# Loading the modulation weights by halves of the rows instead of halves of the columns

## The chip, the cores and the metric

The kernel runs on one core of a Trainium2 chip. The metric is the time of one execution in device microseconds (us). A core has a matrix engine (TensorE, PE in the profile), a vector engine (VectorE, DVE), a scalar engine (ScalarE, ACT), GpSimd (POOL) and a sync engine (SP) that here only issues DMAs. The DMAs of all of them run on the core's 16 DMA engines. On-chip memory (SBUF) has 128 partitions; a tile's row lies in one partition.

## What is computed

One layer of a diffusion trunk for 512 latent tokens and 128 context tokens of width 2048, all in fp32. Each sub-layer is modulated by six vectors of 2048 values, which come from the conditioning vectors:

```python
def modulation(cvec, w_mod, b_mod):
    m = jax.nn.silu(cvec) @ w_mod + b_mod          # w_mod: (2048, 6 * 2048)
    return m[..., None, :]

def trunk_layer(x, mod, lp, layer_idx, h0, ctx_k, ctx_v, rope):
    sh1, sc1, g1, sh2, sc2, g2 = jnp.split(mod, 6, axis=-1)
    h = rmsnorm(x, lp['g_pre1']) * (1 + sc1) + sh1
    t, k, v, h_fin = token_mixer(h, lp, layer_idx, h0, ctx_k, ctx_v, rope)
    x = x + g1 * rmsnorm(t, lp['g_post1'])
    h = rmsnorm(x, lp['g_pre2']) * (1 + sc2) + sh2
    f = expert_choice_ffn(h, lp['w_router'], lp['w_e_gate'], lp['w_e_up'], lp['w_e_down'])
    return x + g2 * rmsnorm(f, lp['g_post2']), k, v, h_fin
```

The token mixer starts with `h @ w_in`, so it needs `sh1` and `sc1`, the first two groups of 2048 columns of `m`. It goes on with a gated recurrence, differential attention and an output projection; after it come 16 experts of three matrices each.

## The kernel before

Every fp32 weight is used as a sum of two parts: ScalarE copies a loaded tile to `w_hi` (L339), VectorE computes `w_lo` = raw - `w_hi` (L348), and TensorE multiplies with both. A tile that is loaded is a block of 128 partitions x 2048 values (8 KB a partition, 1 MB in all).

The stages follow one another in one written-out order on every engine. First comes the modulation stage, which this case is about: for the groups g = 0 (`sh1`) and g = 1 (`sc1`), 16 blocks each of `w_mod` are loaded (block k holds rows 128k to 128k+127, columns 2048g to 2048g+2047; a row of `w_mod` in HBM is 48 KB long), split and multiplied by the four columns of `c_hl` (L385, L386). The raw tile has NRAW = 4 slots, `w_hi` and `w_lo` have two. In this stage a split is done in two halves of the columns (`fine=True`), so that TensorE can start on the first half while the second is split; but the split of a block starts only when `raw_loaded` has the full count INC = 32, that is when both DMAs of the block have landed.

All loads of weights go through SP's queue in a fixed order. `load` (L432 to L436) waits until the block that held the slot before has been split (`lo_ready`) and then issues two DMAs, each of which adds 16 to `raw_loaded`. Behind the 32 blocks of `w_mod` stand, in the same queue, the blocks of `w_in` for the values projection and all later weights.

During group 0 ScalarE issues the loads of the tokens, five of 1 MB (`x_in`, L800 and L802), after blocks 4, 6, 8, 10 and 12. GpSimd writes zeros to the buffer for the experts' sum (`d_f`, L594, five stores of 1 MB). During group 1 TensorE also turns the five token tiles (`turn_x`, L1739) after blocks 2, 5, 8, 11 and 14, ScalarE squares them (L775) and both copy the results out of PSUM.

When group 1 is done its row is copied out (`m_row`, L1165 and L808) and turned (L1727), the scale `A1` is computed (L1154), the tokens are scaled and split (L790, L793, L1159), and the values projection starts on TensorE (L419 to L421, first at 138.6 us). From there on the in-projection, the heads, the output projection and the experts follow. Modulation groups 2 to 5 are computed later, beside the in-projection, on VectorE (L1261), from `mod_raw`, which one DMA of 1 MB a block fills (L471); the change leaves those loads alone.

Of the kernel before, what the change touches and what calls it, by code (L numbers as in the profile page):

```python
# [22 lines left out]
P = 128  # L23
D = 2048
# [7 lines left out]
NH, HD = 8, 64  # L32
# [13 lines left out]
NRAW = 4  # L46
# [56 lines left out]
def trunk(nc, a, out_ctx, out_lat, out_k, out_v, out_state):  # L103
    ctx = ExitStack()
    with ctx:
# [3 lines left out]
        def at(name, shape, dt, offset):  # L109
            size = int(np.prod(shape[1:])) * 4  # L110
            assert offset % 32 == 0 and offset + size <= nc.sbuf_usable_end, (name, offset, size)
            return nc.alloc_sbuf_tensor_at(name, shape, dt, offset=offset)
# [15 lines left out]
        raw = at("raw", [P, NRAW, D], F32, raw_at)  # L128
# [179 lines left out]
        for name, (early, _) in LATER.items():  # L308
            S[name] = S[early]
# [18 lines left out]
        def half_of(p):  # L328
            return slice(p * 1024, (p + 1) * 1024)
# [101 lines left out]
        def _(sp):  # L431
            def load(quad, j, parts):  # L432

                sp.wait_ge(lo_ready, 2 * (quad * NRAW + j + 1))
                for dst, src in parts:
                    sp.dma_start(dst, src).then_inc(raw_loaded[j], INC // 2)  # L436

            w_mod, w_in = a["w_mod"][0], a["w_in"][0]
            with sp.Fori(0, 2) as g:
                for k in range(KT):  # L440
                    load(Q_MOD + g * 4 + k // NRAW, k % NRAW,
                         [(raw[:, k % NRAW, half_of(p)], w_mod[k * P:(k + 1) * P, bass.ds(g * D + p * 1024, 1024)])
                          for p in range(2)])

            def wide(w, j, kq, c0):

# [111 lines left out]
        def _(pool):  # L558
# [60 lines left out]
            def load_head(h):  # L619

                pool.dma_start(C["xr"][:], d_proj[bass.ds(h * P, P), :]).then_inc(S["xr_loaded"], 16)
                for i, w in enumerate(("lru_wr", "lru_wi")):
                    pool.dma_start(C["lru_w"][:, i::2, :], a[w][0].rearrange("d b i j -> (b i) d j")[bass.ds(h * P, P)]
                                   ).then_inc(S["lruw_loaded"], 16)
                turns = (("k", "k_turn", 24, "k_loaded"), ("q_in", "q_turn", 16, "q_loaded"))
                for name, _, n, ready in turns:
                    pool.dma_start(C[name][:], d_proj[bass.ds((h + n) * P, P), :]).then_inc(S[ready], 16)
                pool.dma_start(C["k_past"][:], heads(a["cache_k"][0, 0])[:, bass.ds(h * P, P)]
                               ).then_inc(S["kp_loaded"], 16)
                pool.wait_ge(S["m_stored"], 4 * 16)  # L630
                plain()
                for _, turned, n, ready in turns:
                    for r in range(0, P, HD // 2):
                        pool.dma_start(C[turned][r:r + HD // 2, :],
                                       d_proj[bass.ds((h + n) * P + (r ^ (HD // 2)), HD // 2), 0:N_LAT]).then_inc(S[ready], 16)
                pool.dma_start(C["gr"][:], d_proj[bass.ds((h + 8) * P, P), :]).then_inc(S["gr_loaded"], 16)
# [1484 lines left out]
```

## Time and profile before

| | |
|---|---|
| time, median of 3 runs | 3055.2 us (3054.51 to 3056.34) |
| profiled execution, its own time | 3056.34 us |
| span of the profiled execution | 3054.8 us |
| busy: PE, PEld, DVE, ACT, POOL | 94%, 75%, 70%, 51%, 9% of the span |
| bytes moved by DMA | 758.17 MB, mean 248 GB/s |
| mean granted TensorE clock | 0.973 |

The span is divided into stages with different limits, so the shares of the whole span say little about one of them. The views of a stage are asked for with a window, in us from the start of the span. The DMA share of a window is the busy time of the 16 DMA engines over 16 times its length; it can come out a little over 1 because packets that overlap an edge are counted with the window in which they start.

### The profile page before, as it was taken

The page shows a single profiled execution, that of the slowest core. Times are in us where ns is not written, and L with a number is a line of the kernel's source. Part 1 is how long each engine was busy: PE and PEld are TensorE (multiplying, and loading weights), DVE is VectorE, ACT ScalarE, POOL GpSimd, SP SyncE. Part 2 cuts the span into 40 slices and gives each one's busy share as a digit, 9 for nine tenths or more (in the row PEclk, how much of TensorE's full clock was granted, in tenths as well). Part 3 has the DMA queues.
Part 4 walks back from the last instruction along what each step waited for, and adds up shares of the span by engine and source line. Part 5 has one row for each costly group of instructions (what it writes and reads, how often), then busy time and mean ns, then how long its engine had stood idle before and what let it go on. Part 6 is the DMA issues. An engine that isn't in the chain of part 4 may idle for free.

```text
span 3054.8 us, 42269 instructions
## 1 busy us (share of the span) xinstructions
PE 2882.4 (94%) x15607; PEld 2304.1 (75%) x15607; DVE 2141.5 (70%) x1836; ACT 1544.1 (51%) x1469; POOL 289.8 (9%) x349
## 2 busy tenths in 40 slices
PE   5899999999999999989999995999999999999993
PEld 1589999998788888879997774666666666666662
DVE  4737797795566666653344457888888888888886
ACT  4931212213455555542233343777777777777773
POOL 1000000002111111100000000011000000111100
PEclk8999999999999999999999997999999999999997
DMA  9737686683333333344433564899999999999995
GB/s 387 275 92 261 206 273 220 207 286 114 116 115 115 115 115 115 115 150 126 121 111 137 196 231 174 347 372 389 379 389 378 395 386 382 387 379 381 381 393 218
DMA packets 292998, 758.17 MB, mean 248 GB/s; under 512 B 20328, under 2 KB 184736, under 8 KB 228144
## 3 DMA queue, kind: packets, MB, share of 16 engines
q1 hardware_dynamic: 266768, 638.80, 57.5%
q0 software_dynamic: 23680, 102.59, 10.3%
q10 hardware_dynamic: 2480, 15.84, 1.3%
q8 instruction: 44, 0.72, 0.1%
q14 instruction: 26, 0.21, 0.0%
HBM read 700.94 MB, written 56.22 MB: 248 GB/s over the span
## 4 chain that ended last, share of the span: by engine, by line
PE 81%; DVE 9%; DMA 5%; issue 3%; ACT 2%; DVEq 0%; POOL 0%; SPq 0%; POOLq 0%; ACTq 0%
PE ps L419 15%; PE ps L420 14%; PE ps L421 14%; PE ps L1814 8%; PE ps L1816 7%; PE ps L1815 7%; DVE mod_acc L1261 4%; PE ps L1948 2%; PE ps L1950 2%; PE ps L1949 2%; PE ps L1727 2%; DMA raw<-in_w_mod 2%; DVE w_lo L348 1%; PE ps L1877 1%; PE ps L1899 1%
## 5 line engine op out<-in xcount | busy, mean ns | idle before, releaser
L373 DVE TENSOR_TENSOR we_lo<-raw,we_hi 128x2048 fp32r<-128x2048 f32 x384 | 876.4, 2290 | 138.9 <-ACT we_hi L368 137.9
L368 ACT ACTIVATE we_hi<-raw 128x2048 fp32r<-128x2048 f32 x384 | 736.5, 1919 | 287.6 <-PE ps L421 287.6
L1814 PE MATMUL ps<-hi,w_lo 128*128 128x320 f32 x2048 | 647.2, 316 | 9.4 <-DVE w_lo L348 5.1
L1816 PE MATMUL ps<-hi,w_hi 128*128 128x320 f32 x2048 | 634.2, 310 | 0.0
L1815 PE MATMUL ps<-lo,w_hi 128*128 128x320 f32 x2048 | 634.0, 310 | 0.0
L348 DVE TENSOR_TENSOR w_lo<-raw,w_hi 128x2048 fp32r<-128x2048 f32 (+1 forms) x184 | 349.8, 1918 | 254.9 <-ACT w_hi L339 248.7
L339 ACT ACTIVATE w_hi<-raw 128x2048 fp32r<-128x2048 f32 (+1 forms) x184 | 292.5, 1610 | 281.5 <-PE ps L421 156.2
L1814 PEld LDWEIGHTS ps<-hi,w_lo 128*128 128x128 f32 x2048 | 385.8, 188 | 28.2 <-issue 14.9
L419 PE MATMUL ps<-we_hi,xs_lo 128*80 128x512 f32 x1024 | 402.2, 393 | 2.2 <-DVE xs_lo L1658 2.2
L420 PE MATMUL ps<-we_lo,xs_hi 128*80 128x512 f32 x1024 | 402.7, 393 | 0.0
L421 PE MATMUL ps<-we_hi,xs_hi 128*80 128x512 f32 x1024 | 400.1, 391 | 0.0
L1815 PEld LDWEIGHTS ps<-lo,w_hi 128*128 128x128 f32 x2048 | 385.9, 188 | 1.4
L1816 PEld LDWEIGHTS ps<-hi,w_hi 128*128 128x128 f32 x2048 | 385.5, 188 | 0.0
L1261 DVE SCALAR_TENSOR_TENSOR mod_acc<-mod_raw,sc,mod_acc 128x2048 f32<-128x2048 f32 x120 | 276.7, 2347 | 3.6
L419 PEld LDWEIGHTS ps<-we_hi,xs_lo 128*80 128x80 f32 x1024 | 151.6, 148 | 87.2 <-issue 2.8
L421 PEld LDWEIGHTS ps<-we_hi,xs_hi 128*80 128x80 f32 x1024 | 151.6, 148 | 84.2 <-issue 0.5
L420 PEld LDWEIGHTS ps<-we_lo,xs_hi 128*80 128x80 f32 x1024 | 151.7, 148 | 82.3 <-issue 0.4
L419 PE MATMUL ps<-we_hi,hid_lo 128*80 128x512 f32 x512 | 202.3, 395 | 0.5 <-DVE hid_lo L1678 0.4
L421 PE MATMUL ps<-we_hi,hid_hi 128*80 128x512 f32 x512 | 200.7, 392 | 0.0
L420 PE MATMUL ps<-we_lo,hid_hi 128*80 128x512 f32 x512 | 200.5, 392 | 0.0
L1948 PE MATMUL ps<-hi,w_lo 128*128 128x320 f32 x512 | 160.9, 314 | 14.7 <-DVE lo L1448 9.6
L1949 PE MATMUL ps<-lo,w_hi 128*128 128x320 f32 x512 | 159.6, 312 | 0.0
(339 smaller groups left out, 3704.5 us busy)
## 6 DMA issues: line engine op xcount, KB each, us to landing
raw<-in_w_e_gate SPq DMA_DIRECT2D x128, 1024.0 KB, 7.2
raw<-in_w_e_up SPq DMA_DIRECT2D x128, 1024.0 KB, 6.9
raw<-in_w_e_down SPq DMA_DIRECT2D x128, 1024.0 KB, 12.0
raw<-in_w_in SPq DMA_DIRECT2D x144, 512.0 KB, 5.1
mod_raw<-in_w_mod SPq DMA_DIRECT2D x64, 1024.0 KB, 5.1
raw<-in_w_mod SPq DMA_DIRECT2D x64, 512.0 KB, 7.7
raw<-in_w_o SPq DMA_DIRECT2D x64, 512.0 KB, 4.7
d_proj<-stage POOLq DMA_DIRECT2D x32, 320.0 KB, 3.3
```

What stands on the lines that cost most here:

```text
L339: act.activation(w_hi[:, j % NHL, s], raw[:, j, s], ACT.Copy).then_inc(hi_ready, 1 if fine else 2)
L348: dve.tensor_tensor(w_lo[:, j % NHL, s], raw[:, j, s], w_hi[:, j % NHL, s].bitcast(F32), ALU.subtract).then_inc(lo_ready, 1 if fine else 2)
L368: act.activation(we_hi[:, k % NEH, :], raw_slot(k), ACT.Copy).then_inc(hi_ready, 2)
L373: TTn(we_lo[:, k % NEH, :], raw_slot(k), we_hi[:, k % NEH, :].bitcast(F32), ALU.subtract).then_inc(lo_ready, 2)
L419: pe.matmul(out, s_lo, m_hi, start=start, stop=False)
L420: pe.matmul(out, s_hi, m_lo, start=False, stop=False)
L421: return pe.matmul(out, s_hi, m_hi, start=False, stop=stop)
L1261: last = STT(mod_acc[:, v, :], w, c, mod_acc[:, v, :], ALU.mult, ALU.add)
L1814: pe.matmul(out, wl, hi[:, k, ms], start=(k % 16 == 0), stop=False)
L1815: pe.matmul(out, wh, lo[:, k, ms], start=False, stop=False)
L1816: last = pe.matmul(out, wh, hi[:, k, ms], start=False, stop=(k == KT - 1))
L1948: pe.matmul(out, wl, hi[:, k, ms], start=(k % 8 == 0), stop=False)
```

## The change

In the modulation stage a block of `w_mod` is still loaded by two DMAs of 512 KB. Before, each brought 1024 of the 2048 columns for all 128 partitions (128 rows of 4 KB). Now each brings all 2048 columns for 64 partitions: the first DMA fills partitions 0 to 63, the second partitions 64 to 127 (64 rows of 8 KB each). `HD` is 64. Slots, semaphores, counts, waits and the order of the queue stay as they were, and so does what every other engine does.

```diff
             with sp.Fori(0, 2) as g:
                 for k in range(KT):
                     load(Q_MOD + g * 4 + k // NRAW, k % NRAW,
-                         [(raw[:, k % NRAW, half_of(p)], w_mod[k * P:(k + 1) * P, bass.ds(g * D + p * 1024, 1024)])
-                          for p in range(2)])
+                         [(raw[r:r + HD, k % NRAW, :], w_mod[k * P + r:k * P + r + HD, bass.ds(g * D, D)]) for r in (0, HD)])
```

## Rows read from the trace of the kernel before

**Rows 1.** The page: the span in 40 equal slices (76.4 us each).
```profile
PE   5899999999999999989999995999999999999993
DMA  9737686683333333344433564899999999999995
GB/s 387 275 92 261 206 273 220 207 286 114 116 115 115 115 115 115 115 150 126 121 111 137 196 231 174 347 372 389 379 389 378 395 386 382 387 379 381 381 393 218
```

**Rows 2.** Windows of the modulation stage: busy us and counts, PEclk, DMA share, GB/s.
```profile
10.00:30.00 20.00, 10.04 (x33) 3.16 (x33) 9.72 (x9) 9.71 (x12) 2.66 (x5) 1.00 1.01 402
30.00:50.00 20.00, 13.37 (x40) 3.50 (x40) 11.80 (x10) 9.72 (x11) 0.00 (x0) 0.75 1.02 412
50.00:70.00 20.00, 11.16 (x36) 2.87 (x37) 11.81 (x11) 10.38 (x12) 0.00 (x0) 0.85 1.03 414
70.00:85.00 15.00, 12.79 (x54) 4.02 (x52) 10.55 (x9) 10.79 (x11) 0.00 (x0) 0.86 1.00 398
105.00:115.00 10.00, 10.00 (x61) 5.87 (x59) 9.01 (x11) 9.62 (x12) 0.00 (x0) 1.00 0.95 338
```

**Rows 3.** The chain of waits, 0 to 175 us, in order: start, us, what.
```profile
2.30 5.33 DMA raw<-in_w_mod
...
18.36 15.99 DMA raw<-in_w_mod
...
53.39 12.92 DMA raw<-in_w_mod
...
100.55 3.57 PE ps L1739 x32
...
133.12 1.13 DVE m_row L1165
...
138.60 0.76 PE ps L419
```

**Rows 4.** DMA issues from 0 to 200 us: count, KB each, median us to landing.
```profile
raw<-in_w_mod SPq DMA_DIRECT2D x64, 512.0 KB, 7.7
...
d_f<-zero POOLq DMA_DIRECT2D x5, 1024.0 KB, 10.5
x_in<-in_x_sample ACTq DMA_DIRECT2D x4, 1024.0 KB, 8.0
...
x_in<-in_x_prompt ACTq DMA_DIRECT2D x1, 1024.0 KB, 8.6
```

**Rows 5.** DMA queues, 66 to 78 us: packets, MB, share of 16 engines' time.
```profile
q1 hardware_dynamic: 1065, 3.88, 81.1%
```

**Rows 6.** DMA, 2078 to 2090 us, expert stage, weights alone.
```profile
DMA packets 699, 5.07 MB, mean 423 GB/s; under 512 B 80, under 2 KB 80, under 8 KB 80
...
q1 hardware_dynamic: 699, 5.07, 101.5%
```

**Rows 7.** DMA, 2071 to 2077 us, expert stage, a gather into `xs` beside the weights.
```profile
DMA packets 236, 1.69 MB, mean 281 GB/s; under 512 B 30, under 2 KB 30, under 8 KB 30
...
q1 hardware_dynamic: 142, 1.03, 61.3%
q0 software_dynamic: 94, 0.66, 41.8%
```

**Rows 8.** DMA queue of GpSimd, 1868 to 1872 us: a store of 128 partitions.
```profile
q0 software_dynamic: 128, 0.92, 55.9%
```

**Rows 9.** ScalarE's splits of a block in the modulation stage, and VectorE's.
```profile
79.11 2.01 ACT L339 ACTIVATE w_hi<-raw 128x1024 fp32r<-128x1024 f32 x2 [0.60 <-DMA raw<-in_w_mod]
...
124.62 2.36 DVE L348 TENSOR_TENSOR w_lo<-raw,w_hi 128x1024 fp32r<-128x1024 f32 x2 [0.70 <-ACT w_hi L339]
```

## The prediction

> **What bounds the kernel now.** I read the page's 40 slices first, to see where loads could matter at all [rows 1]. In most slices PE is at 9 tenths; the first is an exception, with PE at 5 and DMA at 9. The change touches only loads of that slice and the start of the next. Then I asked for windows of the stage [rows 2]: from 10 to 85 us the 16 DMA engines are busy all the time (share 1.00 to 1.03) at 398 to 414 GB/s, while PE, DVE and ACT are busy about half of it, and up to 85% towards its end. From 105 to 115 us PE is busy 10.00 of 10.00 us and DMA falls to 0.95 at 338 GB/s: TensorE is the limit there, because the turning of the tokens (3.57 us every three blocks) is added. The chain of waits says the same in order of time: long pieces of "DMA raw<-in_w_mod" up to 79 us, then PE, and the first matmul of the values projection at 138.60 us [rows 3]. What follows is the rest of the kernel, in which nothing waits for a fixed moment: whatever that first matmul is late by, the end is late by.
>
> So the question is whether the stream of w_mod gets faster or slower. A few us faster would bring little, since PE takes over as the limit at about 87 us. Much slower makes the whole stage DMA bound.
>
> **The change part by part.** Computation, waits and slots are the same. The stage issues 64 DMAs of 512 KB as before [rows 4], 33.55 MB. A block needed both DMAs before and needs both now, so no consumer gains or loses by the new cut itself. Only two things change: the size of a row and the set of partitions that one DMA writes.
>
> *The size of a row.* From 66 to 78 us SP's queue moved 3.88 MB, which is 947 rows of 4 KB, in 81.1% of 16 x 12 us = 155.7 us of engine time [rows 5]: 164 ns a row. With 8 KB rows, 5.07 MB or 619 rows took 101.5% of 192 us = 194.9 us [rows 6]: 315 ns a row. Two short rows cost 328 ns, one long row 315, so the gain is 13 ns per 8 KB, and with 128 such rows on 16 engines 0.10 us a block. For the roughly 20 blocks that pass while DMA is the limit this is 2 us, for all 32 it is 3.3. It is the whole gain that the rows offer.
>
> *The set of partitions.* No direct load in this trace fills exactly one half of the partitions with long rows. The nearest row is the experts' gather, 80 rows of 8 KB to partitions 0 to 79, so 64 of its 80 rows go to the lower half. Beside it the total falls to 281 GB/s [rows 7], from 423 a few us later [rows 6], and the engines do not idle: shares of 61.3% and 41.8% make 103%. The 1.69 MB are 206 rows in 1.031 x 96 = 99.0 us of engine time, 480 ns a row instead of 315. Taken apart, the gather's 80 rows took 501 ns each, and the 126 rows of weights beside them, an ordinary load of all partitions, 467 ns. Is it GpSimd's queue? A store from all 128 partitions in the same queue took 0.559 x 64 us = 35.8 us for its 112 long rows, 319 ns each [rows 8]. So neither the queue nor the length of a row explains it. What is left is where the rows go, or that a gather's rows are picked one by one; I take the first as more likely, since the plain load beside it slowed down too.
>
> If a half of the partitions can take in only half of the full rate, then during the first DMA of a block 16 engines push into a path made for 8 of them, and the same during the second. Each 8 KB row then holds its engine for 2 x 315 = 630 ns. There are 4096 such rows (64 DMAs x 64), 256 an engine if they are spread evenly, so the stream takes 256 x 0.630 = 161.3 us. The engines take each queue in order, so all are in a first DMA together and then in a second together, unless they drift apart.
>
> Here a rule of the Trainium skill bears on the row. "SBUF — State Buffer", section "Door 1: The DMA port swizzle", says that partitions 0 to 63 reach only 8 of the 16 ports by which DMA enters SBUF and 64 to 127 the other 8; it gives 196 GB/s for 1 MiB into 64 partitions against 328 into 128, and its neighbouring section says that two DMAs at once, one to each half, bring only 6% more. By that the 33.55 MB take 33.55 / 0.208 = 161 us as an estimate from the page, where the undisturbed rows here would make it 256 x 0.315 = 81 us; the fall to 281 GB/s beside the gather speaks for the page.
>
> *Both bounds of that cost.* Below: 630 ns falls back to 315 if first and second DMAs overlap perfectly. Between: at the 480 ns of the gather's window it is 256 x 0.480 = 123 us. Above: in that window the lower half took 64 + 63 rows, 1.04 MB in 6 us, 173 GB/s, and at that rate the stream takes 194 us. I take 161, since in this change every row is of the crowded kind, and in the gather's window less than two thirds were.
>
> *What else the engines carry.* The tokens and the zeros are ten transfers of 1 MB [rows 4], 80 rows of 8 KB an engine, 80 x 0.315 = 25.2 us if they add fully. When one engine does such a row its neighbour has the crowded path to itself, so some of it is free. Between 0 and 25.2 I take half, 12.6 us.
>
> *The tail.* After the last block has landed: two halves of w_hi, 2.0 us, and the rest of w_lo, 1.2 us [rows 9], the last matmuls, some 1.5 us, and from m_row to the first values matmul 138.60 - 133.12 = 5.5 us [rows 3]; together 10 us. The turning, the squares and the copies, which set the pace at the end of the stage before, now lie inside the waits for blocks that come every 5 us, and cost nothing. Without that cover the turning would be 5 x 3.6 = 18 us. The first values blocks stand behind w_mod in the queue, but four slots of 1 MB come in within the 10 us of the tail.
>
> **The sum.** First packets at 2.3 us [rows 3], + 161.3 + 12.6 + 10 = 186.2 us for the first values matmul, against 138.6: 47.6 us later. On the profiled execution's own time, 3056.3, that is 3103.9. The median shown is 1.1 lower, so I predict 3103.
>
> **The rivals.**
> 1. *Both halves fill each other's gaps; nothing is lost.* Up to four blocks, eight DMAs, may be in flight, and their landing takes 7.7 us on the median against 2.5 us for a block's bytes, so engines have room to drift until half of them write below while the others write above. Against it: engines that get ahead run dry and have to wait for the next block, which is issued only after the slowest engine has landed its share, and start it together again. The stream then gains the 0.10 us a block: 3053, within 0.2% of now (6 us, about what a measurement of this kernel can tell from no change). That this stage's gather slowdown came from picking single rows leads to the same number. This is the case on the other side; it decides as soon as a row stays under about 420 ns, (138.6 + 6 - 2.3 - 25.2 - 10) / 256. Chance 0.17.
> 2. *Part of it.* The engines are apart some of the time, 480 ns a row: 2.3 + 123 + 25.2 + 10 = 160.5, 22 us later, 3077 (+6 to +30). For it: the rows beside the gather show just this figure; against it: that was a mixed load. Chance 0.16.
> 3. *Longer rows pay.* A gain over 6 us would need 25 ns a row on all 32 blocks or more, with PE no limit; the rows give 13. Chance 0.02.
> 4. *The forecast,* +30 to +80 us. Chance 0.65.
>
> **The numbers.** The likeliest case gives 3103; its own bounds are 2.3 + 161.3 + 0 + 10, +35, and 2.3 + 194 + 12.6 + 10, +80. The range takes in case 2 as well: 3061 to 3136, and leaves out cases 1 and 3, 0.19. Slower by over 0.2%: 0.81; same 0.17; faster 0.02.
>
> **What the profile after would show.** If right: from 10 us to about 165 us the DMA share stays near 1 but at 200 to 240 GB/s, 8 KB rows in SP's queue take near 600 ns, the chain of waits is "DMA raw<-in_w_mod" up to the end of group 1, and the first values matmul is near 186 us, with the rest of the kernel unchanged behind it. If 8 KB rows there take some 310 to 340 ns at over 400 GB/s, case 1 holds and the argument from the gather was wrong. What would spoil the sum with the mechanism right: more drift than I allow, tokens and zeros hidden entirely or adding fully, and TensorE at the lower of its two clock levels for longer at the start of the values projection, where it has idled more.

## Result and the profile after

| | before | after |
|---|---|---|
| median of 4 runs | 3055.8 us (3054.5 to 3058.8) | 3109.0 us (3104.6 to 3114.6) |
| profiled execution, own time | 3056.3 us | 3106.6 us |
| first values matmul (L419) | 138.60 us | 187.79 us |

The ratio is 1.0174, 95% interval 1.0154 to 1.0193: the change costs 47 to 59 us. 3103 was forecast, in a range of 3061 to 3136. In the profiled executions 49.2 of the 50.3 us between them arise before the first values matmul, so the place is settled at once.

The page's slices of the changed kernel (77.6 us each now), against [rows 1]:

```profile
PE   4689999999899999998999997899999999999994
...
DMA  9955866965433333325433374799999999999995
GB/s 283 237 159 163 269 218 209 287 212 186 128 115 120 119 114 116 119 79 175 128 110 133 134 267 174 302 385 382 376 381 385 385 393 378 394 378 378 390 382 226
```

The first slice had 387 GB/s before and has 283 now, with DMA just as busy; the second stays DMA bound. From the third on the pattern is that of before, shifted. The windows of the stage, answering to [rows 2] (busy us and counts, granted clock, DMA share, GB/s):

```profile
10.00:30.00 20.00, 9.92 (x33) 3.15 (x33) 9.71 (x9) 11.59 (x13) 2.65 (x5) 1.00 1.02 251
30.00:50.00 20.00, 9.03 (x24) 2.13 (x24) 7.08 (x6) 5.70 (x7) 0.00 (x0) 0.83 1.01 378
50.00:70.00 20.00, 10.73 (x24) 2.55 (x24) 7.41 (x7) 6.71 (x8) 0.00 (x0) 0.52 1.02 289
...
85.00:105.00 20.00, 7.81 (x23) 1.79 (x22) 6.84 (x6) 6.01 (x6) 0.00 (x0) 0.67 1.02 247
105.00:125.00 20.00, 14.04 (x54) 5.61 (x53) 11.58 (x16) 12.27 (x13) 0.00 (x0) 0.67 1.02 233
...
145.00:165.00 20.00, 16.04 (x79) 8.83 (x80) 13.48 (x16) 11.74 (x14) 0.00 (x0) 0.83 1.02 236
165.00:185.00 20.00, 16.09 (x100) 9.82 (x98) 13.97 (x20) 13.18 (x17) 0.00 (x0) 0.91 1.03 306
```

The share stays at 1.0 to the end of the stage, while the rate is 233 to 251 GB/s in all windows but three: 30 to 50 and 50 to 70 us, in which zeros are stored beside the loads, and the last, in which the loads of `w_in` have begun. Here is the trap in such a table: a share of 1.02 alone says "the DMA engines work at their limit" in both kernels; only the rate beside it shows that in one of them they are held up. PE, which was busy 10.00 of 10.00 us in [rows 2] from 105 us on, now waits. The stretch nearest the old rate, 30 to 50 us, comes up again below.

The queues of the changed kernel from 140 to 160 us, where the weights are alone (packets, MB, share):

```profile
DMA packets 720, 4.72 MB, mean 236 GB/s; under 512 B 144, under 2 KB 144, under 8 KB 144
...
q1 hardware_dynamic: 720, 4.72, 101.4%
```

4.72 MB are 576 rows of 8 KB in 1.014 x 320 us of engine time: 563 ns a row, against 315 in [rows 6] for rows of the same length.

The chain of waits of the changed kernel, answering to [rows 3]:

```profile
38.90 25.12 DMA raw<-in_w_mod
...
93.86 17.67 DMA raw<-in_w_mod
...
147.95 13.44 DMA raw<-in_w_mod
...
165.65 11.98 DMA raw<-in_w_in
...
182.31 1.13 DVE m_row L1164
...
187.79 0.76 PE ps L419
```

It is "DMA raw<-in_w_mod" nearly all the way, no turning of tokens stands on it, and its last wait is for a block of w_in, which the prediction had counted as hidden. What TensorE did at that time is told with the tail below.

### The profile page after: what moved, and what is told of

Same layout as the page of the kernel before. It is cut to its first block, busy times and chain, and to the rows that moved or that the text cites. A ratio compares the mean times of both kernels' runs of the same rounds, so it can differ in the third digit from the quotient of the medians.

```text
span 3105.1 us, 42269 instructions
## 1 busy us (share of the span) xinstructions
PE 2898.4 (93%) x15607; PEld 2309.1 (74%) x15607; DVE 2141.4 (69%) x1836; ACT 1544.1 (50%) x1469; POOL 291.0 (9%) x349
## 4 chain that ended last, share of the span: by engine, by line
PE 78%; DVE 9%; DMA 7%; issue 3%; ACT 2%; SPq 0%; DVEq 0%; POOL 0%; ACTq 0%; POOLq 0%
PE ps L419 14%; PE ps L420 14%; PE ps L421 14%; PE ps L1813 7%; PE ps L1815 7%; PE ps L1814 7%; DVE mod_acc L1260 3%; DMA raw<-in_w_mod 3%; PE ps L1947 2%; PE ps L1949 2%; PE ps L1948 2%; PE ps L1726 2%; DVE w_lo L348 1%; PE ps L1876 1%; PE ps L1898 1%
## 5 line engine op out<-in xcount | busy, mean ns | idle before, releaser
L419 PE MATMUL ps<-we_hi,xs_lo 128*80 128x512 f32 x1024 | 402.5, 393 | 2.2 <-DVE xs_lo L1657 2.2
L419 PEld LDWEIGHTS ps<-we_hi,xs_lo 128*80 128x80 f32 x1024 | 151.9, 148 | 87.4 <-issue 3.2
L419 PE MATMUL ps<-we_hi,hid_lo 128*80 128x512 f32 x512 | 202.4, 395 | 0.5 <-DVE hid_lo L1677 0.4
```

Of the source, the lines that this page charges most:

```text
L419: pe.matmul(out, s_lo, m_hi, start=start, stop=False)
```

## The experiments

Eleven kernels were run, each beside the kernel before on the same chip. The row times are worked out from the queue lines as above: share x 16 x window / rows.

### Is it the place, the length or the number of the rows?

Every other partition in place of a half, the same 64 rows of 8 KB a DMA:

```diff
-  [(raw[:, k % NRAW, half_of(p)], w_mod[k * P:(k + 1) * P, bass.ds(g * D + p * 1024, 1024)]) for p in range(2)]
+  [(raw[r:P:2, k % NRAW, :], w_mod[k * P + r:(k + 1) * P:2, bass.ds(g * D, D)]) for r in (0, 1)]
```

> Two DMAs of 64 rows of 8 KB a block as in the changed kernel, but the first fills the even partitions and the second the odd ones, so both reach all over SBUF. If the slowdown comes from crowding into one half of the partitions, a row takes 310 to 380 ns in SP's queue and the time is 3052 to 3065 us. If it comes from 64 rows a DMA (four an engine), or from reading rows of 8 KB at a pitch of 48 KB, nothing changes against the changed kernel: about 570 ns a row and 3100 to 3115 us.

Measured: 3059.6 us, ratio to before 1.0004 (0.9994 to 1.0013). All partitions in one DMA:

```diff
+  [(raw[:, k % NRAW, :], w_mod[k * P:(k + 1) * P, bass.ds(g * D, D)])]
...
-  sp.dma_start(dst, src).then_inc(raw_loaded[j], INC // 2)
+  sp.dma_start(dst, src).then_inc(raw_loaded[j], INC // len(parts))
```

> One DMA of 1 MB a block, 128 rows of 8 KB in all partitions. Crowding theory: 315 ns a row, the 2 us that longer rows pay, so 3052 to 3056 us, the same as before within 0.2%. If reading long rows at this pitch is what is slow: 3090 us or more.

Measured: 3056.6 us, ratio 0.9996 (0.9987 to 1.0006). SP's queue from 50 to 70 us, first with every other partition, then with one DMA:

```profile
q1 hardware_dynamic: 903, 5.92, 70.9%
```

```profile
q1 hardware_dynamic: 832, 6.05, 72.1%
```

These are 314 and 312 ns a row, as forecast for longer rows, and all queues together, with the tokens, move 423 and 424 GB/s. So neither the length of the rows, nor the 48 KB between them in HBM, nor 64 rows a DMA costs anything that the runs can tell from none. Halves with the old short rows:

```diff
+  [(raw[r:r + HD, k % NRAW, half_of(p)], w_mod[k * P + r:k * P + r + HD, bass.ds(g * D + p * 1024, 1024)])
+   for r in (0, HD) for p in range(2)]
```

(four DMAs of 256 KB a block, and the counts that wait for them doubled in this stage)

> Rows of 4 KB as in the kernel before, but each DMA of 256 KB fills only one half of the partitions (both column halves for partitions 0 to 63, then both for 64 to 127). Crowding theory: as slow as the changed kernel, 230 to 240 GB/s in the stage, 3100 to 3118 us. If the length of the rows is the cause: about 3055 us.

Measured: 3108.3 us, ratio 1.0162 (1.0145 to 1.0179). Its queue from 140 to 160 us:

```profile
q1 hardware_dynamic: 1373, 4.49, 103.5%
```

1096 rows of 4 KB at 302 ns, against 164 in [rows 5]. The half alone brings the whole loss, whatever the rows are. These three together leave the place of the rows as the cause.

A row has two places, though: in SBUF and in `w_mod`. In all of these runs partition p takes row 128k + p, so a DMA that keeps to half of the partitions also keeps to 64 neighbouring rows of HBM, and no run parts the two. What speaks for SBUF is the load of the tokens, which comes from another tensor and goes to all 128 partitions. Its queue from 66 to 78 us, in the kernel before and in the changed one:

```profile
q10 hardware_dynamic: 144, 1.05, 21.2%
```

```profile
q10 hardware_dynamic: 143, 1.05, 34.3%
```

That is 318 ns a row before and 514 beside the crowded stream. The gather of [rows 7], from yet another tensor, slowed the plain load beside it in the same way. Both support the side of SBUF; neither is a test of it.

### How long one half is filled at a time

The same four quarters of 32 partitions in two orders:

```diff
+  [(raw[r:r + 32, k % NRAW, :], w_mod[k * P + r:k * P + r + 32, bass.ds(g * D, D)]) for r in (0, 64, 32, 96)]
```

> Rows of 8 KB, each block in four DMAs of 32 partitions, in the order 0, 64, 32, 96, so that the halves take turns every two rows of an engine instead of every four. If the crowding is of the moment and engines stay together: 3095 to 3115 us, as the changed kernel. If a drift of some 1 us between engines is enough to fill both halves, part comes back: 3065 to 3095 us. If place is not the cause: as the changed kernel.

Measured: 3092.2 us, ratio 1.0123 (1.0105 to 1.0141). Then with `for r in (0, 32, 64, 96)`:

> As the four DMAs of 32 partitions of the run with the order 0, 64, 32, 96, but in the order 0, 32, 64, 96, so that the same half comes twice running. If what gave part of the time back there (3092 us) is that the halves take turns more often: this is as slow as the changed kernel, rows of 560 to 600 ns and 3100 to 3112 us. If it is only that the DMAs are smaller: 3087 to 3097 us as there.

Measured: 3109.3 us, ratio 1.0165 (1.0148 to 1.0182). The queue from 125 to 145 us, order 0, 64, 32, 96 and then order 0, 32, 64, 96:

```profile
q1 hardware_dynamic: 1064, 5.81, 101.0%
```

```profile
q1 hardware_dynamic: 852, 4.66, 102.4%
```

456 ns a row against 576, with DMAs of the same size and number. So it is crowding of the moment: if the halves take turns twice as often, 17 us come back. That the engines then get far enough apart to fill both halves at once is the natural reading, but the trace does not name the engine of a row, so it is argued, not shown.

The lower half through SP's queue and the upper through GpSimd's (each with its own semaphores; zeros stored after the stage):

```diff
+  with pool.Fori(0, 2) as g:
+      for k in range(KT):
+          pool.wait_ge(lo_ready, 2 * ((Q_MOD + g * 4 + k // NRAW) * NRAW + k % NRAW + 1))
+          pool.dma_start(raw[HD:P, k % NRAW, :], a["w_mod"][0][k * P + HD:(k + 1) * P, bass.ds(g * D, D)]
+                         ).then_inc(raw_upper[k % NRAW], 16)
```

> Rows of 8 KB and the same halves of the partitions, but the lower half of each block comes through SP's queue and the upper one through GpSimd's, with a wait on both; zeros late. If the loss needs both halves to stand one behind the other in one queue, the two queues now interleave row by row on each engine and engines get apart: rows of 310 to 400 ns and 3043 to 3065 us. If engines still meet in the same half: as the changed kernel with late zeros, about 3100 us.

Measured: 3096.8 us, ratio 1.0127 (1.0111 to 1.0142). The queues from 105 to 125 us:

```profile
q0 software_dynamic: 381, 2.48, 51.0%
q1 hardware_dynamic: 371, 2.39, 49.4%
```

539 ns a row in GpSimd's queue and 541 in SP's: still crowded. Two queues do not make the two halves flow freely side by side; the idea that engines taking turns between queues fall out of step misses in the main. Part of the loss does come back: the run to compare with is the changed kernel with late zeros (below), which has 595 ns a row and 3107.4 us, some 11 us more. "DMA: Bandwidth & Descriptors" of the Trainium skill, section "Rules for kernel authors", advises against two transfers to disjoint halves of the partitions, from one issuing engine or two, since both run on the same 16 engines and serialize. The trace agrees with the advice, at 244 GB/s. The reason given does not account for the loss here: the two halves of the columns in the kernel before share the same 16 engines too, and run at 398 to 414 GB/s [rows 2].

### The two groups apart

The new cut where `g == 0`, the old one in the other group:

> The new cut for the 16 blocks of group 0 alone. In the changed kernel the last block of group 0 is split at 111.6 us, in the kernel before at 79.1: 32.5 us later. Group 1 then runs as before, with TensorE as its limit. Theory that each group is slow by its own bytes: first values matmul at 171 us, time 3085 to 3092 us. If group 1 catches up: less than 3080 us.

> The new cut for group 1 alone, in which TensorE was the limit before at some 3.1 us a block with 341 GB/s asked of DMA. At 235 GB/s a block takes 4.46 us, so the cover is not enough: 79.1 + 16 x 4.46 + 12.7 = 163 us for the first values matmul, 25 later, 3078 to 3084 us. If TensorE's work hid it: 3055 to 3062 us. The two groups together exceed the whole change (49 us), since in each the other kernel's slack is lost once.

Measured against the kernel before: 3087.9 us, ratio 1.0094 (1.0077 to 1.0110), for group 0 alone and 3082.6, ratio 1.0082 (1.0065 to 1.0099), for group 1 alone. Their first values matmuls, from TensorE's timeline, group 0 first:

```profile
168.70 0.76 PE L419 MATMUL ps<-w_hi,lo 128*128 128x512 f32 x1 [2.86 <-DVE lo L1161]
```

```profile
163.73 0.77 PE L419 MATMUL ps<-w_hi,lo 128*128 128x512 f32 x1 [2.86 <-DVE lo L1161]
```

30.1 and 25.1 us later than before, forecast 32.5 and 25. Group 1, which TensorE limited before, is not protected by that: the crowded stream needs more than TensorE does. The two add up to 55 us where the whole change costs 49, as forecast.

### The zeros

The stores of zeros after the stage, with a wait of VectorE on them before the tile's memory is used again:

```diff
             leave(pool)
+            pool.wait_ge(S["a1_ready"], 2)
             for t in range(TT):
...
+            dve.wait_ge(S["zero_stored"], TT * 16)
             for u in range(32):
```

> The kernel before, with the five stores of zeros issued after the modulation stage instead of in its first part. They took 5.24 MB of a stretch in which DMA is the limit at 411 GB/s. If a microsecond of that stretch is a microsecond at the end: 12 us less, the first values matmul at 126 us and the time 3043 to 3047 us. If TensorE's own work in the second half takes the gain back: 0 to 3 us less.

Measured: 3046.7 us, ratio to before 0.9966 (0.9952 to 0.9979), first values matmul at 129.25 us. The zeros take 12.8 us, if 5.24 MB move at 411 GB/s; 9.3 us of them come through at the first values matmul, which was expected at 126 us and is 3 us later than that. The same in the changed kernel:

> The changed kernel with the zeros moved in the same way. From 26 to 50 us the changed kernel moved 3.72 MB of weights beside 4.19 MB of zeros, at 331 ns a row, so uncrowded. Theory that only writes into one half crowd each other and a store out of SBUF does not: without the zeros those weights take 3.72 MB / 235 GB/s = 16 us instead of 24, so 8 us less than the changed kernel, 3095 to 3105 us, and rows of 560 to 580 ns in that stretch. If zeros and weights simply added: 13 us or more less, 3090 to 3096 us.

Measured: 3107.4 us, ratio 1.0163 (1.0147 to 1.0178): nothing gained against the changed kernel, and its first values matmul at 188.97 us. Both cases of the expectation missed. The changed kernel from 28 to 44 us, zeros in q0, and then the one with late zeros from 140 to 160 us:

```profile
q0 software_dynamic: 384, 2.84, 47.5%
q1 hardware_dynamic: 392, 2.57, 39.6%
q10 hardware_dynamic: 93, 0.76, 14.3%
```

```profile
q1 hardware_dynamic: 682, 4.46, 101.1%
```

Beside the zeros a row of weights takes 39.6% x 256 us / 314 = 323 ns, which is near the uncrowded figure. The likely reason, which no run tests, is that while some engines read zeros out of SBUF, fewer push weights into the same half. The first part of the expectation held in direction (weights without zeros need longer a row), but without the zeros the weights took 595 ns a row 100 us later too, where the changed kernel has 563. It looks as if the zeros left the engines a little apart and that lasted; no run shows this, and it stays open.

Late zeros with one DMA of 1 MB a block:

> The kernel before with one DMA of 1 MB a block (128 rows of 8 KB) and late zeros. If both gains add: 12 us from the zeros and up to 2 from the longer rows, 3041 to 3046 us.

Measured: 3043.1 us, ratio 0.9957 (0.9943 to 0.9970), first values matmul at 125.92 us. It beats both kernels of this case; that it also beats late zeros alone (3046.7 us) is within the intervals.

## Why the prediction came out near, step by step

- *A half takes in about half of the rate.* Right in the loss, shown by the runs with every other partition, with one DMA and with short rows in halves; that SBUF is the side on which it arises is supported but not separately shown. The prediction read it from a gather beside a plain load [rows 7]. The Trainium skill's "SBUF — State Buffer", section "Door 1: The DMA port swizzle", lists for each of the 16 ports groups of four neighbouring partitions, so that every other partition reaches all ports, and partitions 0 to 63 reach 8 of them. With 314 ns a row for every other partition against 563 for halves the trace agrees. The estimate from the page, 196 GB/s and 6% more, is 208 GB/s; the stream made 236, and the measurement decides.
- *630 ns a row.* Mis-sized: 563 with weights alone, and less beside zeros and tokens. The prediction doubled the time of a row, but the crowded stream keeps 236 of 423 GB/s, 56% and not 50%. The rows of SP's queue below hold an engine 80.7% of 173 us, 139.6 us instead of 161.3.
- *Tokens and zeros at 12.6 us.* Mis-sized the other way: 11.7% and 8.5% of 173 us are 20.2 and 14.7, together 35 us. But this is engine time and no price: the weights beside the zeros had the faster rows, 323 ns, and moving the zeros out gained nothing at the end. Splitting the time of the engines by queue gives a right sum, with terms that are not independent.
- *The tail of 10 us.* Mis-sized: the last w_mod block is split from 175.19 us on, so 12.6 us. Two steps that the prediction put at nothing stand in it. One is the first values block: it landed 2.5 us after the last of w_mod, and ScalarE and VectorE have its split ahead of the copies in their order. The other is the last of the five turnings, which "now lie inside the waits for blocks": TensorE has it between the last two blocks, from 176.47 us on, and ends its last matmul of the stage at 182.29 us, when VectorE too is free for `m_row` (182.31). ScalarE's half of that copy waited for TensorE. So the values block alone does not explain the longer tail; the lines stand below.
- *The sum* of 186.2 us for the first values matmul against 187.79 owes its closeness to these errors cancelling: -21.7, +22.4 and +2.6. With them the sum is 189.5, and the 1.7 too many lie mostly in the shares, which add up to 100.9% of the 173 us. That the number came so near is in part luck.
- *Everything behind is merely shifted.* Right: 50.3 us in all, 49.2 at the first values matmul.
- *The rivals.* "Both halves fill each other's gaps" is refuted; "part of it", at 480 ns a row, fits the order 0, 64, 32, 96 with 456 ns but not this change. "Longer rows pay" is refuted as a gain of over 6 us: the ratio of one DMA a block, 0.9996, cannot be told from none, and its interval reaches from 4 us less to 2 us more. With late zeros one DMA a block has its first values matmul 3.3 us earlier than two, in one trace of each; the 2 us of the prediction fit both.

The queues of the changed kernel from 2 to 175 us, on which the second and third points rest:

```profile
q1 hardware_dynamic: 5463, 34.23, 80.7%
q10 hardware_dynamic: 1008, 5.35, 11.7%
q0 software_dynamic: 1072, 5.30, 8.5%
```

For the tail, TensorE's timeline, the chain of waits on VectorE and ScalarE's timeline:

```profile
176.47 3.96 PE L1738 MATMUL ps<-diag,x_in 128*128 128x128 f32 x32
...
181.89 0.40 PE L386 MATMUL ps<-w_hi,c_hl 128*4 128x512 f32 x1
```

```profile
178.75 2.36 DVE w_lo L348 x2
181.11 1.20 DVE xT L1139 x2
182.31 1.13 DVE m_row L1164
```

```profile
182.32 1.01 ACT L807 ACTIVATE m_row<-ps 4x1024 f32<-4x1024 f32 x1 [1.68 <-PE ps L386]
```

## What to carry to other kernels

Cut a large load by columns, by every other row, or not at all, but not into contiguous halves of the partitions: each such DMA kept only 56% of the rate here. Two queues, or shorter turns between the halves, gave only part of it back here. Read the rate beside the DMA share, since a crowded engine counts as busy. In a stretch bound by DMA, ask which transfers need not be there; in the kernel before, five stores of zeros moved by two waits were worth 0.3%. In the changed kernel, bound by DMA as well, the same move gained nothing, so the transfer that costs has to be tried and not only added up.

## What had not been expected

Stores out of SBUF cost the crowded loads beside them little: 386 GB/s in all from 28 to 44 us, against 236 for the loads alone. From 26 to 50 us the changed kernel loaded 4.77 MB (q1 and q10) beside 4.19 MB of zeros; with late zeros it loaded 5.62 MB in the same window. So the stores were not free, but 4.19 MB of them cost 0.85 MB of loads, 3.6 us at 235 GB/s. The slower rows of the later stream took that gain away again. The queues with zeros and then without:

```profile
q0 software_dynamic: 563, 4.19, 47.5%
q1 hardware_dynamic: 568, 3.72, 39.2%
q10 hardware_dynamic: 144, 1.05, 13.8%
```

```profile
q1 hardware_dynamic: 701, 4.57, 83.5%
q10 hardware_dynamic: 144, 1.05, 17.9%
```

The rate of a crowded stream is not one number: 223, 236, 234, 244 and 290 GB/s with late zeros, in the changed kernel, in quarters 0, 32, 64, 96, in two queues and in quarters 0, 64, 32, 96.
